# Matrix-memory mixer: gate rows broadcast as a high and a low half, the normalizer moved from a division into the norm's variance, the last head's steps re-ordered

### Which function is being tuned?

```python
def mlstm_chunkwise(q, k, v, log_i, log_f):
    b, h, s, dk = q.shape
    dv = v.shape[-1]
    L = M_CHUNK
    nc = s // L

    def to_chunks(t):
        t = t.reshape((b, h, nc, L) + t.shape[3:])
        return jnp.moveaxis(t, 2, 0)

    qc, kc, vc, ic, fc = (to_chunks(t) for t in (q, k, v, log_i, log_f))
    causal = jnp.tril(jnp.ones((L, L), dtype=bool))

    def step(carry, inp):
        C, n, m = carry
        qb, kb, vb, ib, fb = inp
        F = jnp.cumsum(fb, axis=-1)
        D = F[..., :, None] - F[..., None, :] + ib[..., None, :]
        D = jnp.where(causal, D, -jnp.inf)
        m_t = jnp.maximum(F + m[..., None], jnp.max(D, axis=-1))
        decay = jnp.exp(F + m[..., None] - m_t)
        W = jnp.exp(D - m_t[..., None])
        Sm = jnp.einsum('bhtk,bhsk->bhts', qb, kb) * W
        num = (decay[..., None] * jnp.einsum('bhtk,bhkv->bhtv', qb, C)
               + jnp.einsum('bhts,bhsv->bhtv', Sm, vb))
        den = decay * jnp.einsum('bhtk,bhk->bht', qb, n) + jnp.sum(Sm, axis=-1)
        hb = num / jnp.maximum(jnp.abs(den), jnp.exp(-m_t))[..., None]
        w_last = W[..., -1, :]
        d_last = decay[..., -1]
        C_new = d_last[..., None, None] * C + jnp.einsum('bhs,bhsk,bhsv->bhkv', w_last, kb, vb)
        n_new = d_last[..., None] * n + jnp.einsum('bhs,bhsk->bhk', w_last, kb)
        return (C_new, n_new, m_t[..., -1]), hb

    init = (jnp.zeros((b, h, dk, dv), jnp.float32),
            jnp.zeros((b, h, dk), jnp.float32),
            jnp.zeros((b, h), jnp.float32))
    _, hs = lax.scan(step, init, (qc, kc, vc, ic, fc))
    return jnp.moveaxis(hs, 0, 2).reshape(b, h, s, dv)

def mlstm_mixer(u, w_in, conv_w, conv_b, w_q, w_k, w_v, b_i, b_f, norm_w, skip, w_out):
    bsz, s, _ = u.shape
    proj = u @ w_in
    xm, z, o_pre, i_pre, f_pre = jnp.split(
        proj, [M_INNER, 2 * M_INNER, 3 * M_INNER, 3 * M_INNER + M_HEADS], axis=-1)
    xc = jax.nn.silu(causal_dwconv(xm, conv_w, conv_b))
    xch = xc.reshape(bsz, s, M_HEADS, M_DV)
    xmh = xm.reshape(bsz, s, M_HEADS, M_DV)
    q = jnp.einsum('bshd,hde->bhse', xch, w_q).astype(jnp.float32) * (M_DK ** -0.5)
    k = jnp.einsum('bshd,hde->bhse', xch, w_k).astype(jnp.float32)
    v = jnp.einsum('bshd,hde->bhse', xmh, w_v).astype(jnp.float32)
    log_i = jnp.transpose((i_pre + b_i).astype(jnp.float32), (0, 2, 1))
    log_f = jnp.transpose(jax.nn.log_sigmoid((f_pre + b_f).astype(jnp.float32)), (0, 2, 1))
    h_tilde = jnp.transpose(mlstm_chunkwise(q, k, v, log_i, log_f), (0, 2, 1, 3))
    o = jax.nn.sigmoid(o_pre.astype(jnp.float32)).reshape(bsz, s, M_HEADS, M_DV)
    hh = o * h_tilde
    mu = jnp.mean(hh, axis=-1, keepdims=True)
    var = jnp.mean(jnp.square(hh - mu), axis=-1, keepdims=True)
    hn = ((hh - mu) * lax.rsqrt(var + EPS)).reshape(bsz, s, M_INNER)
    hn = (hn * norm_w.astype(jnp.float32)).astype(u.dtype)
    y = (hn + skip * xc) * jax.nn.silu(z)
    return y @ w_out
...
def second_block(x, ln_g, final_g, m_w_in, m_conv_w, m_conv_b, m_w_q, m_w_k, m_w_v, m_b_i, m_b_f,
              m_norm_w, m_skip, m_w_out, r_w_in, r_conv_w, r_conv_b, r_w_a, r_b_a, r_w_x, r_b_x,
              r_lam, r_w_out):
    for layer in range(DEPTH_2):
        u = rmsnorm_2(x, ln_g[layer])
        j = layer // N_MIXERS
        if layer % N_MIXERS == 0:
            y = mlstm_mixer(u, m_w_in[j], m_conv_w[j], m_conv_b[j], m_w_q[j], m_w_k[j], m_w_v[j],
                            m_b_i[j], m_b_f[j], m_norm_w[j], m_skip[j], m_w_out[j])
        else:
            y = rglru_mixer(u, r_w_in[j], r_conv_w[j], r_conv_b[j], r_w_a[j], r_b_a[j],
                            r_w_x[j], r_b_x[j], r_lam[j], r_w_out[j])
        x = x + y
    return rmsnorm_2(x, final_g)
```

### Which lines change?

- The two broadcast rows of each head (the stabilizer m and the negated running maximum) are written once as halves: the high halves in partitions 0 to 3, the low ones in partitions 32 to 35 of fp32r tiles of 36 rows, zero in between. `sel` has ones for both halves, and each cast is one fp32r matmul over 36 rows where it was a float32 matmul over 4. `gates_m` has four more VectorE operations, and `m_first` two memsets.
- Per head VectorE no longer forms the reciprocal of the normalizer or multiplies the output gates by it. The numerator times the output gate goes unscaled into the mean and the variance. The bound of the normalizer is squared on ScalarE with a scale of sqrt(EPS*S/P) and added to the sum of squares, in place of EPS as the bias of the logarithm.
- In the last head the mean's matmul goes between the high and the low products of the panel p0+4; `gate(0)` goes behind the squares on ScalarE and behind the sums on VectorE; `gate(3)` goes behind `weigh(2)`; the zeroing of the gate weights `gw` goes to the end of the head and covers only the blocks that no load writes, and SyncE issues the first gate weights behind the first three RG-LRU panels.

```diff
@@ -54,6 +54,8 @@
...
 
 MH = 4
+LO_ROWS = 32
+DEN_MOST = 1e19
 MT = 4
 MQ = 2
...
@@ -251,12 +253,13 @@
...
         mask4_at = place[0]
         mask4 = sb("mask4", [P, NMASK, 2 * P], U8)
+        keep_at = place[0]
         keep = sb("keep", [P, S], F32)
         cap = sb("cap", [P, P], F32)
...
         rstd = sb("rstd", [P, S], F32)
         hf = sb("hf", [P, 2, S], F32)
-        sel = sb("sel", [MH, MH, P], F32)
+        sel = sb("sel", [LO_ROWS + MH, MH, P], F32R)
         mask_d = sb("mask_d", [P, 1, P], U8)
         small = sb("small", [P, 16], F32)
...
@@ -360,8 +363,8 @@
...
         r12 = sb("r12", [P, S], F32, a)
         bcol = sb("bcol", [P, NT, MH], F32, a)
-        rneg = keep[0:MH, :]
-        mst = sb("mst", [MH, S], F32, [mask4_at])
+        rneg2 = sb("rneg2", [LO_ROWS + MH, S], F32R, [keep_at])
+        mst2 = sb("mst2", [LO_ROWS + MH, S], F32R, [mask4_at])
         end_m = a[0]
 
...
@@ -697,12 +701,13 @@
...
                 load(R_GP[i][c], r_in[:, RW + (i * RT + c) * P:RW + (i * RT + c + 1) * P], 8, P)
 
-            r_gate_weights(0)
             for i in range(RG):
                 for what in r_order(i):
...
                         for c in range(RT):
                             load(R_XP[i] + c, r_in[:, (i * RT + c) * P:(i * RT + c + 1) * P], 8, P)
+                        if i == 0:
+                            r_gate_weights(0)
                     elif isinstance(what, tuple):
                         for e in range(4):
...
@@ -745,9 +750,12 @@
...
                 steps.link(pool.affine_select(out=pairs, in_=pairs, compare_op=ALU.is_ge, fill=0.0, base=h - 1,
                                               pattern=[[2 * h, nb], [0, h]], channel_multiplier=-1))
-            steps.link(pool.memset(sel[:], 0.0))
-
-            pool.affine_select(out=sel[:], in_=sel[:], compare_op=ALU.not_equal, fill=1.0, base=0,
+            steps.link(pool.memset(sel[:].bitcast(F32), 0.0))
+
+            pool.affine_select(out=sel[:], in_=sel[:].bitcast(F32), compare_op=ALU.not_equal, fill=1.0, base=0,
+                               pattern=[[-1, MH], [0, P]], channel_multiplier=1).then_inc(consts, 1)
+            pool.wait_ge(consts, 1)
+            pool.affine_select(out=sel[:], in_=sel[:].bitcast(F32), compare_op=ALU.not_equal, fill=1.0, base=-LO_ROWS,
                                pattern=[[-1, MH], [0, P]], channel_multiplier=1).then_inc(consts, 1)
             with pool.Fori(0, R_P // RING) as i:
...
@@ -761,7 +769,7 @@
...
         @block.tensor
         def _(pe):
-            def products(p, outs, hi, lo, kt, i=0, per=0, need=None):
+            def products(p, outs, hi, lo, kt, i=0, per=0, need=None, between=None):
 
                 def at(k, o):
...
@@ -785,6 +793,8 @@
...
                             pe.matmul(dst, w_hi[:, s, c], hi[:, k, :], start=(k == 0), stop=False)
                             pe.matmul(dst, w_hi[:, s, c], lo[:, k, :], start=False, stop=False)
+                    if between:
+                        between()
                     panel_split(pe, p, i, per)
                     for o, dst in enumerate(outs):
...
@@ -796,10 +806,10 @@
...
                     pe.wait_ge(taken[t % RING], t // RING + i * (per // RING))
 
-            def dense(p, t, i=0, per=0, per_t=None, hi=h_hi, lo=h_lo, kt=8, need=None, width=1):
+            def dense(p, t, i=0, per=0, per_t=None, hi=h_hi, lo=h_lo, kt=8, need=None, width=1, between=None):
                 for e in range(width):
                     bank_ready(t + e, i, per if per_t is None else per_t)
-                products(p, [bank[(t + e) % RING][:] for e in range(width)], hi, lo, kt, i, per, need)
+                products(p, [bank[(t + e) % RING][:] for e in range(width)], hi, lo, kt, i, per, need, between)
 
             def normed(n):
...
@@ -1044,9 +1054,10 @@
...
                 aux_released(pe, 7, AUX_M[7] + i * M_AUX[7])
                 pe.wait_ge(mst_made, 1)
-                pe.matmul(bank[7][:], sel[:, i, :], mst[:], start=True, stop=True).then_inc(m_cast, 1)
+                rows = sel[:, i, :]
+                pe.matmul(bank[7][:], rows, mst2[:], start=True, stop=True).then_inc(m_cast, 1)
                 aux_released(pe, 5, AUX_M[5] + i * M_AUX[5])
-                pe.matmul(bank[5][:], sel[:, i, :], rneg, start=True, stop=True).then_inc(r_cast, 1)
+                pe.matmul(bank[5][:], rows, rneg2[:], start=True, stop=True).then_inc(r_cast, 1)
 
             def m_inputs(i):
...
@@ -1129,10 +1140,13 @@
...
                     mm.then_inc(num_done, 1)
 
-                dense(p0 + 4, t0 + 12)
-                free(5, 2)
-                pe.wait_ge(hsum_made, (i + 1) * (MT - 1))
-                pe.matmul(bank[5][:], ones_m[:], rstd[:], start=True, stop=True).then_inc(mean_done, 1)
+                def mean():
+                    free(5, 2)
+                    pe.wait_ge(hsum_made, (i + 1) * (MT - 1))
+                    pe.matmul(bank[5][:], ones_m[:], rstd[:], start=True, stop=True).then_inc(mean_done, 1)
+                dense(p0 + 4, t0 + 12, between=mean if i == MH - 1 else None)
+                if i < MH - 1:
+                    mean()
                 dense(p0 + 5, t0 + 13)
                 if i < MH - 1:
...
@@ -1678,17 +1692,22 @@
...
                     tile_taken(act, t0 + 12 + c)
                     act.activation(zs[:, c, :], zs[:, c, :], ACT.Silu).then_inc(z_made, 1)
-                gate(0)
+                if i < MH - 1:
+                    gate(0)
+                act.wait_ge(den_bound, i + 1)
+                act.activation(den, den, ACT.Square, scale=(EPS * S / P) ** 0.5).then_inc(den_sq, 1)
                 for d in range(MT):
                     act.wait_ge(hc_made, i * MT + (d + 1))
...
                         act.wait_ge(msq_used, i * MT + (d - 1))
                     act.activation(sq[:, d % 2, :], og[:, d, :], ACT.Square).then_inc(msq_made, 1)
+                if i == MH - 1:
+                    gate(0)
                 gate(1)
                 if i < MH - 1:
                     gate(2)
                 act.wait_ge(var_done, i + 1)
-                act.activation(rstd[:], bank[6][:], ACT.Ln, bias=eps).then_inc(aux_free[6], 1)
+                act.activation(rstd[:], bank[6][:], ACT.Ln).then_inc(aux_free[6], 1)
                 act.wait_ge(aux_free[6], AUX_M[6] + 2 + i * 2)
                 act.activation(rstd[:], rstd[:], ACT.Exp, scale=-0.5).then_inc(mrs_made, 1)
...
@@ -2173,8 +2192,13 @@
...
             def gates_m():
                 link(dve.tensor_tensor_scan(gr[:], gb[:], gb[:], 0.0, ALU.max, ALU.max))
-                dve.tensor_tensor(mst[:], gr[:], gF[:], ALU.add)
-                link(dve.tensor_scalar(rneg, gr[:], -1.0, None, ALU.mult))
+                dve.tensor_tensor(gF[:], gr[:], gF[:], ALU.add)
+                dve.tensor_scalar(rneg2[0:MH, :], gr[:], -1.0, None, ALU.mult)
+                link(dve.tensor_scalar(gr[:], gr[:], -1.0, None, ALU.mult))
+                link(dve.tensor_copy(mst2[0:MH, :], gF[:]))
+                dve.tensor_tensor(mst2[LO_ROWS:LO_ROWS + MH, :], gF[:], mst2[0:MH, :].bitcast(F32), ALU.subtract)
+                link(dve.tensor_tensor(rneg2[LO_ROWS:LO_ROWS + MH, :], gr[:], rneg2[0:MH, :].bitcast(F32),
+                                       ALU.subtract))
                 dve.sem_inc(mst_made, 1)
 
...
@@ -2224,6 +2248,8 @@
...
             def m_first():
                 link(dve.memset(xm[:, :, 0:PAD], 0.0))
+                dve.memset(mst2[:].bitcast(F32), 0.0)
+                link(dve.memset(rneg2[:].bitcast(F32), 0.0))
                 first_sums()
                 both_roots()
...
@@ -2284,16 +2310,10 @@
...
                     dve.sem_inc(aux_free[b], 1)
 
-                dve.wait_ge(aux_free[4], AUX_M[4] + 2 + i * 2)
-                link(dve.tensor_tensor(den, den, enm, ALU.max))
-                link(dve.reciprocal(den, den))
-                for d in range(MT):
-                    dve.wait_ge(o_made, i * MT + (d + 1))
-                    dve.tensor_tensor(og[:, d, :], og[:, d, :], den, ALU.mult).then_inc(den_used, 1)
                 for d in range(MT):
                     t = t0 + 8 + d
+                    dve.wait_ge(o_made, i * MT + (d + 1))
                     dve.wait_ge(num_done, i * MT + (d + 1))
-                    dve.wait_ge(den_used, i * MT + (d + 1))
                     dve.tensor_tensor(og[:, d, :], bank[t % RING][:], og[:, d, :], ALU.mult)\
                        .then_inc(taken[t % RING], 1)
...
@@ -2302,6 +2322,8 @@
...
                         dve.wait_ge(hsum_made, i * (MT - 1) + (d - 1))
                         dve.tensor_tensor(rstd[:], rstd[:], og[:, d, :], ALU.add).then_inc(hsum_made, 1)
+                dve.wait_ge(aux_free[4], AUX_M[4] + 2 + i * 2)
+                dve.scalar_tensor_tensor(den, enm, DEN_MOST, den, ALU.min, ALU.max).then_inc(den_bound, 1)
 
                 def gate(d):
...
@@ -2316,18 +2338,24 @@
...
```

(22 more changed lines are left out.)

### What did one profiled run look like?

How to read it: one execution, slowest core, us unless ns; L and a number is a source line. 1 busy time by engine, 2 the same in 40 slices (tenths; PEclk the granted TensorE clock), 3 DMA queues, 4 the chain that set the end, 5 groups by cost and what they waited for, 6 DMA issues and landing times.

```text
span 1668.0 us, 21466 instructions
## 1 busy us (share of the span) xinstructions
PE 1635.0 (98%) x7637; PEld 1339.5 (80%) x7637; DVE 840.9 (50%) x1265; ACT 819.1 (49%) x1086; POOL 710.8 (43%) x933
## 2 busy tenths in 40 slices
PE   7999999999999999999999999999999999999997
PEld 6888888888888888888887878877877877788875
DVE  3566667631124212121255668258258258679676
ACT  6467776743334323142357545345345444654764
POOL 7353332356666555555574646445535631000000
PEclk9999999999999999999999999999999999999999
DMA  6231221123333333333332322322412313232311
GB/s 205 77 89 55 61 73 57 58 67 110 94 108 101 89 101 98 92 100 101 90 99 76 78 65 81 106 64 65 125 51 76 114 39 94 87 91 75 101 57 60
DMA packets 251095, 142.94 MB, mean 86 GB/s; under 512 B 6161, under 2 KB 249618, under 8 KB 251026
## 3 DMA queue, kind: packets, MB, share of 16 engines
q1 hardware_dynamic: 251026, 142.00, 29.3%
HBM read 139.89 MB, written 2.10 MB: 85 GB/s over the span
## 4 chain that ended last, share of the span: by engine, by line
PE 73%; DVE 5%; ACT 1%; issue 0%; DVEq 0%; ACTq 0%
PE bank L786 19%; PE bank L787 19%; PE bank L792 19%; PE bank L1127 2%; PE bank L777 2%; PE bank L779 2%; PE bank L778 2%; PE bank L1106 1%; PE bank L1091 1%; PE bank L1090 1%; PE bank L1089 1%; DVE xT L2100 1%; DVE w_lo L2377 1%; PE bank L1217 1%; PE bank L1218 1%; PE bank L1219 1%
## 5 line engine op out<-in xcount | busy, mean ns | idle before, releaser
L757 POOL TENSOR_TENSOR w_lo<-raw,w_hi 128x256 fp32r<-128x256 f32 x896 | 700.4, 814 | 674.9 <-ACT w_hi L1305 674.8
L1305 ACT ACTIVATE w_hi<-raw 128x1024 fp32r<-128x1024 f32 x264 | 277.5, 1056 | 531.4 <-PE bank L792 474.6
L786 PE MATMUL bank<-h_hi,w_hi 128*128 128x512 f32 x1252 | 497.5, 397 | 0.0
L787 PE MATMUL bank<-h_lo,w_hi 128*128 128x512 f32 x1252 | 487.9, 390 | 0.0
L792 PE MATMUL bank<-h_hi,w_lo 128*128 128x512 f32 x1252 | 309.3, 389 | 0.0
L786 PEld LDWEIGHTS bank<-h_hi,w_hi 128*128 128x128 f32 x1252 | 235.0, 188 | 55.7 <-issue 7.5
L787 PEld LDWEIGHTS bank<-h_lo,w_hi 128*128 128x128 f32 x1252 | 235.1, 188 | 52.3 <-issue 4.3
L792 PEld LDWEIGHTS bank<-h_hi,w_lo 128*128 128x128 f32 x1252 | 235.0, 188 | 48.8
L2100 DVE TENSOR_TENSOR xT<-xT,bank 128x512 f32<-128x512 f32 x103 | 68.2, 685 | 208.2 <-PE bank L792 156.9
L2125 DVE SCALAR_TENSOR_TENSOR fr<-bank,rstd 128x512 f32<-128x512 f32 x32 | 22.1, 692 | 133.6 <-PE bank L792 128.0
L786 PE MATMUL bank<-f_hi,w_hi 128*128 128x512 f32 x224 | 87.1, 389 | 0.0
(11 more groups left out here) (410 smaller groups left out, 2680.2 us busy)
## 6 DMA issues: line engine op xcount, KB each, us to landing
raw<-in_w_ff SPq DMA_DIRECT2D x64, 512.0 KB, 4.0
raw<-in_w_in SPq DMA_DIRECT2D x56, 512.0 KB, 3.7
raw<-in_m_w_in SPq DMA_DIRECT2D x48, 512.0 KB, 3.9
raw<-in_r_w_in SPq DMA_DIRECT2D x24, 512.0 KB, 3.7
raw<-in_m_w_out SPq DMA_DIRECT2D x16, 512.0 KB, 3.3
raw<-in_r_w_out SPq DMA_DIRECT2D x16, 384.0 KB, 3.1
raw<-in_w_up_b SPq DMA_DIRECT2D x8, 512.0 KB, 4.1
raw<-in_w_out SPq DMA_DIRECT2D x8, 512.0 KB, 4.1
```

What stands on the lines that cost most here:

```text
L757: ins = pool.tensor_tensor(w_lo[:, s, part], raw[:, s, part], w_hi[:, s, part].bitcast(F32), ALU.subtract)
L786: pe.matmul(dst, w_hi[:, s, c], hi[:, k, :], start=(k == 0), stop=False)
L787: pe.matmul(dst, w_hi[:, s, c], lo[:, k, :], start=False, stop=False)
L1305: act.activation(w_hi[:, p % RING, :], raw[:, p % RING, :], ACT.Copy).then_inc(hi_ready[p % RING], 1)
```

### How fast was the old version?

| | before |
|---|---|
| time, median of 3 runs | 1672.15 us (1671.86 to 1672.67) |
| the profiled execution's own time | 1669.99 us |
| its span in the profile | 1668.0 us |
| TensorE matmul busy | 1635.0 us (98%), 7637 instructions |
| TensorE weight load busy | 1339.5 us (80%) |
| VectorE busy | 840.9 us (50%), 1265 instructions |
| ScalarE busy | 819.1 us (49%), 1086 instructions |
| GpSimd busy | 710.8 us (43%), 933 instructions |
| mean granted TensorE clock | 0.997 |

### What happened to the run time?

New time over old: 0.9982, so close to no change.

| | before | after |
|---|---|---|
| time, median | 1672.0 us (15 runs, 1668.91 to 1672.96) | 1668.45 us (15 runs, 1667.1 to 1669.67) |
| ratio to before | | 0.9982, 95% interval 0.9974 to 0.9989 |
| span of the profiled execution | 1668.0 us | 1665.2 us |
| TensorE matmul busy | 1635.0 us | 1629.7 us |
| VectorE busy | 840.9 us | 823.3 us |

The runs of the kernel before fall into two groups, four of 1668.9 to 1670.4 us and eleven of 1671.8 to 1673.0 us, and its profiled execution (1669.99 us) belongs to the lower one, so the two profiles differ by less than the two medians. What separates the groups stays open. A recorded ratio is not the quotient of the two medians and can differ from it by up to 0.0006.

What follows compares the result with a forecast made beforehand. TensorE, busy for 98% of the span, was taken as the bound. Savings of 5.6 + 1.0 + 1.4 + 1.0 = 9.0 us gave 1663.2 us, range 1658.5 to 1666.5.

Steps and rivals of the forecast that it cites:

- The four added VectorE operations could cost TensorE 2 us: In gates_m ahead of the first head: four added operations could cost TensorE 2 us, named as standing against the savings.
- TensorE is busy for 98% of the span and has no waits in the first three heads, so what leaves it counts in full: Where the change acts: TensorE, 98% busy with nil waits in the first three heads, gains every saving in full.
- Each cast saves 0.7 us, eight times, 5.6 us: Casts on TensorE: each float32 cast becomes one matmul of about 0.23 us, saving 0.7 us eight times, 5.6 us.
- The wait of 1.0 us before the last head's variance goes: Last head: with the division gone and the mean earlier, the sums are ready and TensorE's 1.0 us wait goes.
- The first wait of 1.92 us before the last projection stays: Last head: 1.92 us stays, as VectorE's chain to the first my_lo begins with gate(2), behind TensorE's own panel.
- The second wait there shrinks by 1.4 us: Last head's projection: the 1.85 us wait shrinks by about the 1.55 us memset between two my_lo, summed as 1.4.
- Half of the slow 2 us behind the second wait comes back: Last head's projection: matmuls behind the second wait were taken to run 2 us slow; half, 1.0 us, returns, an estimate.
- The strongest way to the other side: Projection: late gate weights hold ScalarE, later panels miss high halves, TensorE idles over 10 us: near 1675 us, slower 0.02.

### Why was the prediction wrong: four added VectorE operations were left out of the sum, and the slack of VectorE was not looked at?

The main cause of the small gain: the high and low halves of the broadcast rows, which make each cast (the matmul that copies such a row to all partitions) cheaper for TensorE, cost VectorE four more operations in front of the first head (4.1 us), and the first cast waits for what stands behind them in VectorE's list. TensorE idled for 3.2 us and then ran eight matmuls at 1.2 GHz, together 4.5 us. With those operations left out and all else as changed, the kernel took 1663.43 us instead of 1668.45, 5.0 us less, and its profile had neither the wait nor the slow matmuls. The halves put into the kernel before by themselves gave a ratio of 0.9998 (0.9989 to 1.0007): within some 1.5 us they save as much as they cost.

Point by point:

- The four added VectorE operations could cost TensorE 2 us: this is the step that failed most. They were named and left out of the sum, and put at less than half of the 4.5 us that they cost. They take 4.1 us of VectorE, and the bank that the first cast writes had been released only 0.44 us ahead of it. They work on four partitions and are not shorter for that: an addition of 4x512 took 0.68 us, a multiplication of 128x512 took 0.69. The four added ones took 0.84 to 1.22 us each, where full-width subtractions in the same profile took 0.68 to 1.23. The Trainium skill, page "VectorE: DVE Perf Modes", section "Why `tensor_reduce` can't reduce along partition axis", describes each of the 128 partitions as an independent lane that streams along the free dimension; by that rule a narrow operation costs what a full one does, and the trace agrees (0.68 against 0.69 us).
- TensorE is busy for 98% of the span and has no waits in the first three heads, so what leaves it counts in full: this step failed too. No wait says only that nobody was late, not by how much. In the inputs of heads 1 to 3 VectorE works without a pause, and before the change it released the banks of the projection that follows some 0.85 us before they were wanted (the second of the releasing operations ended near 1038.3, the product started at 1039.17). A saving of 1.25 us of TensorE in each head used that up: 2.0 us came back as waits with a slower restart. With the two releasing operations moved ahead of two others, nothing taken out, these waits were gone and the kernel took 1666.11 us, 2.3 less.
- Each cast saves 0.7 us, eight times, 5.6 us: measured 0.62 us, 4.9 us in all. A cast of the halves advances TensorE by 0.33 us and not by the 0.23 of the dense products, so this term was 0.7 us too large.
- The wait of 1.0 us before the last head's variance goes: it went, with 1.2 us gained.
- The first wait of 1.92 us before the last projection stays: it stayed at 1.92 us, since VectorE's list up to the first tile of the projection's input begins behind TensorE's own panel, for which VectorE waits 3.84 us.
- The second wait there shrinks by 1.4 us: it fell from 1.85 to 0.21 us. Unforeseen was a third wait of 0.84 us: TensorE, no longer held up at the second, is ahead of VectorE at the third.
- Half of the slow 2 us behind the second wait comes back: in the two profiles all of it came back, 1.6 us, of which the third wait took 1.0 again, so 0.6 us stayed where 1.0 was forecast. That this stretch is gone owes something to luck: whether a short wait is followed by the lower clock differs from one profile to another.
- The strongest way to the other side, gate weights that come late and hold ScalarE for over 10 us, did not occur: TensorE has no wait over 2 us in the last head or behind it.

The terms that were summed came to 8.4 us in the profile, the new third wait taken off, where 9.0 were forecast; what was not summed took 6.6 back (4.5 in the first head, 2.0 in the next three). The rest of the measured 3.6 us are small steps of 0.5 us in this stretch, 0.4 us at the start of the kernel, and 0.8 us by which the medians differ more than the two profiles do. With the low halves' operations left out and the two releasing operations moved ahead, the kernel took 1660.33 us, 0.66% faster than before.

On the clock: behind the 3.18 us wait the matmuls started 0.43 us apart at a granted clock of 0.56 for the stretch, and 0.23 us apart at 1.00 afterwards. The Trainium skill, page "TensorE: Matmul & The Clock Gate", section "Wait — 56ns, not 53.3ns?", gives a start-to-start time of 426.7 ns for 512 columns at the lower level and 215.7 ns at the higher; the trace agrees at the lower level, with 0.43 us, and at the higher its 0.227 us is 5% longer, and the measurement decides.

Open: the gap of 0.8 us between the changed kernel and that with float32 casts is too small for its runs, so whether the halves cost or give a little in the whole change isn't settled. How the new norm and the last head's order share the rest was not run apart. That the two together end the wait before the variance and shorten the second wait of the projection is shown: with the halves alone put into the kernel before, these waits measured 1.01 and 2.59 us.

### What carries over to other kernels?

Where an engine is busy for 98% and waits for nothing, look for how early each of its releases comes before counting a saving in full: set the end of the releasing operation against the start of the instruction that needs it. Here those slacks were 0.44 and 0.85 us; a delay of VectorE or a saving of TensorE beyond them turned into waits. Preparing operands so that a matmul gets cheaper is paid on the engine that prepares them, and here rows of four partitions cost as much time as full tiles; put it where nobody stands behind it in the list, and move the releases that the bottleneck engine needs ahead of work that is wanted later.

### What was not expected of the hardware?

- The lower clock doesn't follow waits in a simple way. In the changed kernel it came behind a wait of 3.18 us and behind one of 1.92 us. With the halves alone in the kernel before, waits of 1.92 and 2.59 us in the last head were followed by a granted clock of 1.00 throughout, and with the float32 casts put back a stretch at the lower level began in dense work with no wait before it. Such a stretch cost 1.3 to 1.6 us where nothing else held TensorE, as much as the effects that were studied, so one profile doesn't tell how often a kernel pays it.
- A stretch at the lower clock can also cost nothing. From the projection's first product in the last head to the end of the second wait are 4.81 us in the changed kernel, at a granted clock of 0.65, and 4.81 us at 1.00 with the two releasing operations moved ahead; the wait in it grows from 0.21 to 1.23 us, since VectorE's next my_lo (the low half of the next input tile) sets the end. The view by windows for the two (busy time of TensorE, its weight loads, VectorE, ScalarE and GpSimd, then the granted clock, the DMA share and GB/s):

```profile
1383.46:1388.27 4.81, 4.59 (x12) 3.32 (x13) 4.78 (x7) 2.22 (x4) 3.77 (x4) 0.65 0.25 74
1382.52:1387.33 4.81, 3.27 (x13) 2.10 (x13) 4.78 (x7) 2.22 (x4) 3.77 (x4) 1.00 0.27 81
```

- Behind a wait shorter than 1 us TensorE also loses some 0.15 us more than the wait: gaps of 0.60, 0.36 and 0.38 us cost 0.74, 0.51 and 0.53 us by the starts of the next matmul.
